# GpSimd makes two of the low parts of the first expert item, and the rows of the next item are asked for two pieces later

### What does this kernel compute?

```python
def swiglu(x, w_g, w_u, w_d):
    return (jax.nn.silu(x @ w_g) * (x @ w_u)) @ w_d

def moe_swiglu(x, w_router, b_router, w_g, w_u, w_d):
    logits = (x @ w_router).astype(jnp.float32) + b_router.astype(jnp.float32)
    top_v, top_i = lax.top_k(logits, TOP_K)
    top_w = jax.nn.softmax(top_v, axis=-1)
    combine = jnp.sum(jax.nn.one_hot(top_i, N_EXPERTS, dtype=jnp.float32) * top_w[..., None], axis=-2)
    combine = combine.astype(x.dtype)
    y = jnp.zeros_like(x)
    for e in range(N_EXPERTS):
        y = y + combine[..., e:e + 1] * swiglu(x, w_g[e], w_u[e], w_d[e])
    return y
```

### What does the change do?

GpSimd subtracts the high part of pieces 0 and 2 of the first item, ahead of its wait for the row numbers. VectorE no longer does piece 0 in the middle of the row-number arithmetic; it waits for the count `first_lo` and passes it on to `e_lo`. The order of its remaining work ahead of the first item is now piece 1, first half of the rows, piece 3, second half of the rows. In every item of the loop, ScalarE asks for the next item's rows at `p == 8`, not at `p == 6`.

```diff
+FIRST_POOL = (0, 2)
...
+        first_lo = sem("first_lo")
...
# ScalarE, in the loop over items
-                    if p == 6:
+                    if p == 8:
                         act.wait_ge(scattered, 16 * 2 * TT)
                         load_rows(j + 1)
...
# VectorE, router
             V.tensor_copy(tab[:, :], tabf[:, :]).then_inc(rt_tab, 1)
-            e_low(0, 0)
...
# VectorE, ahead of the first item
+            dve.wait_ge(first_lo, 1)
+            dve.sem_inc(e_lo, 1)
+            e_low(1, 0)
             xg_low_half(0, 0)
-            e_low(1, 0)
+            dve.wait_ge(first_lo, 2)
+            dve.wait_ge(e_lo, 2)
+            dve.sem_inc(e_lo, 1)
+            e_low(3, 0)
             xg_low_half(1, 0)
-            e_low(2, 0)
-            e_low(3, 0)
...
# GpSimd
                 G.tensor_tensor(xrl[tt], X[:, tt, :], xrh[tt], ALU.subtract).then_inc(xr_lo, 1)
+            for o in FIRST_POOL:
+                pool.wait_ge(e_hi, o + 1)
+                hi, lo = parts(o)
+                G.tensor_tensor(lo[:, :], raw_slot(o)[:, :], hi[:, :], ALU.subtract).then_inc(first_lo, 1)
             pool.wait_ge(rt_row, 1)
```

### What did one profiled run look like?

How to read it: one execution, slowest core, us unless ns; L and a number is a source line. 1 busy time by engine, 2 the same in 40 slices (tenths; PEclk the granted TensorE clock), 3 DMA queues, 4 the chain that set the end, 5 groups by cost and what they waited for, 6 DMA issues and landing times.

```text
span 1629.1 us, 20003 instructions
## 1 busy us (share of the span) xinstructions
PE 1584.0 (97%) x7315; PEld 1262.1 (77%) x7315; DVE 1141.4 (70%) x1335; ACT 792.5 (49%) x1083; POOL 180.9 (11%) x114
## 2 busy tenths in 40 slices
PE   8999999999999999999999999889999999999995
PEld 7877778888888888887777788667777777777773
DVE  6888836585343423278888576789988887888876
ACT  5344442253222322153444432667777777777762
POOL 0410004233000000003200043230000000000031
PEclk9999999999999999999999999999999999999998
DMA  5222222315444232212212235199999999999994
GB/s 212 78 91 78 77 92 103 104 65 199 160 188 164 91 129 91 103 66 91 90 66 78 78 117 203 56 376 394 367 393 368 368 375 400 360 367 373 368 402 187
DMA packets 133521, 324.52 MB, mean 199 GB/s; under 512 B 8188, under 2 KB 19836, under 8 KB 132944
## 3 DMA queue, kind: packets, MB, share of 16 engines
q1 hardware_dynamic: 124432, 290.27, 48.5%
q0 software_dynamic: 5872, 21.84, 3.3%
q10 hardware_dynamic: 3152, 11.54, 1.7%
HBM read 297.06 MB, written 27.26 MB: 199 GB/s over the span
## 4 chain that ended last, share of the span: by engine, by line
PE 91%; DVE 3%; DMA 2%; issue 1%; POOL 1%; ACT 1%; ACTq 0%; SPq 0%; DVEq 0%; POOLq 0%
PE bank L1535 15%; PE bank L1537 15%; PE bank L1536 15%; PE bank L1845 8%; PE bank L1847 8%; PE bank L1846 8%; PE bank L1574 4%; PE bank L1575 4%; PE bank L1573 4%; PE bank L1853 3%; PE bank L1813 1%; PE bank L1647 1%; PE bank L1660 1%; POOL item_rows L1484 1%; PE bank L1632 1%
## 5 line engine op out<-in xcount | busy, mean ns | idle before, releaser
L934 DVE TENSOR_TENSOR wlo<-raw,whi 128x1024 fp32r<-128x1024 f32 x170 | 239.8, 1414 | 206.8 <-ACT whi L583 206.4
L1535 PE MATMUL bank<-xth,whi 128*128 128x512 f32 (+1 forms) x976 | 381.3, 391 | 1.6 <-DVE wlo L934 1.6
L1536 PE MATMUL bank<-xtl,whi 128*128 128x512 f32 (+1 forms) x976 | 370.5, 380 | 0.0
L1537 PE MATMUL bank<-xth,wlo 128*128 128x512 f32 (+1 forms) x976 | 370.2, 379 | 0.0
L1164 DVE TENSOR_TENSOR ewlo<-eraw,ewhi 128x2048 fp32r<-128x2048 f32 x129 | 295.3, 2290 | 65.9 <-ACT ewhi L786 65.9
L786 ACT ACTIVATE ewhi<-eraw 128x2048 fp32r<-128x2048 f32 x129 | 246.4, 1912 | 43.0 <-PE bank L1847 43.0
L583 ACT ACTIVATE whi<-raw 128x1024 fp32r<-128x1024 f32 x170 | 178.6, 1051 | 136.7 <-PE bank L1575 123.8
L1535 PEld LDWEIGHTS bank<-xth,whi 128*128 128x128 f32 x976 | 183.9, 188 | 50.4 <-issue 8.5
L1536 PEld LDWEIGHTS bank<-xtl,whi 128*128 128x128 f32 x976 | 184.0, 188 | 36.8 <-issue 3.8
L1537 PEld LDWEIGHTS bank<-xth,wlo 128*128 128x128 f32 x976 | 183.8, 188 | 35.3
L1845 PE MATMUL bank<-ewhi,xgh 128*128 128x512 f32 (+1 forms) x440 | 169.6, 385 | 0.6 <-DVE xgl L1245 0.6
(11 more groups left out here) (300 smaller groups left out, 2376.1 us busy)
## 6 DMA issues: line engine op xcount, KB each, us to landing
eraw<-expert_gu SPq DMA_DIRECT2D x121, 1024.0 KB, 8.1
raw<-dense_w SPq DMA_DIRECT2D x170, 512.0 KB, 3.5
eraw<-expert_dn SPq DMA_DIRECT2D x44, 1024.0 KB, 9.7
eplain<-expert_dn SPq DMA_DIRECT2D x22, 768.0 KB, 10.9
item_rows<-zero POOLq DMA_DIRECT2D x8, 1024.0 KB, 4.6
rows<-item_rows ACTq DMA_DIRECT2D x10, 512.0 KB, 6.0
item_results<-yrows ACTq DMA_DIRECT2D x10, 512.0 KB, 6.8
lngb<-lnrow SPq DMA_DIRECT2D x3, 1024.0 KB, 5.5
```

Source lines behind the costliest of these rows:

```text
L934: V.tensor_tensor(wlo[:, g % SPL, :], raw[:, g % RAW, :], whi[:, g % SPL, :], ALU.subtract).then_inc(lo_done, 1)
L1535: mm(out, wh, xh, start=first, stop=False)
L1536: mm(out, wh, xl, start=False, stop=False)
L1537: return mm(out, wl, xh, start=False, stop=last)
```

### How long did it take before?

| what | value |
|---|---|
| time, median of 3 runs | 1631.32 us |
| lowest and highest run | 1630.09 and 1631.77 us |
| the profiled execution, its own time | 1630.92 us |
| its span in the trace | 1629.1 us |
| TensorE busy, share of the span | 1584.0 us, 97% |
| VectorE, ScalarE, GpSimd busy | 1141.4, 792.5, 180.9 us |
| share of TensorE in the chain of work that ended last | 91% |
| low part of an expert piece on VectorE (128x2048), mean | 2290 ns |
| high part of an expert piece on ScalarE (128x2048), mean | 1912 ns |
| rows of an item back from `item_rows`, median from issue to landing | 6.0 us |

### What did the forecast say?

TensorE, busy 97% of the span, was the bound, so only its stalls could be won: 5.7 - 1.5 = 4.2 us, about 3.3 after weighing a slow clock. Forecast 1628.0 us, range 1626.0 to 1630.4.

### Did it help?

Run time stayed within half a per cent, up by 0.46%.

The changed kernel is slower: 1638.20 us median of 6 runs, against 1630.95 us for the kernel before in the same series. The ratio is 1.0046, with a 95% interval from 1.0032 to 1.0060; it leaves out one of the six executions before, which took 3892.34 us. The profiled execution took 1638.6 us and its span is 1636.8 us (before: 1630.92 and 1629.1 us), so the span is 7.7 us longer.

The account below looks back on a forecast made before the run.

Parts of the forecast that it names:

- GpSimd works beside VectorE for free: First item, router: GpSimd's two subtractions, about 5.2 us a piece until about 1056, were charged only to the scatters' start.
- take 2.2 us off: Router's row-number arithmetic in the first item: the row numbers were to come 2.2 us earlier.
- the strongest way to the other side: GpSimd and VectorE slow each other; router and first pieces slip 5 us more; with slow clock about 1634 us; slower: 0.07.
- The gain from the later request: First item, fourth hidden block: ScalarE issues the tanh before waiting for scatters, saving TensorE's 3.3 us stall plus 2.4 us slow matmuls.
- The cost of the new order on VectorE: Ahead of piece 1: second half of rows waits behind piece 3, piece 1 starts about 1063, not 1059.3; net 1.5 us lost.
- 2.0 us for a hole that this covers: First item: TensorE's old 2.01 us stall for hidden rows, now covered, gives back 2.0 of the 3.7 us lost.
- slow matmuls behind it four in ten: Behind the new hole: the clock slows as at the old one, costing 2.4 us and leaving 1.7 won; four in ten.
- The scatters start 1 to 3 us later: Scatters on GpSimd behind its subtractions: start 1 to 3 us later than 1054.96, hidden by the request's new place.

### Why was the prediction wrong?

The prediction was 1628.0 us, within 1626.0 to 1630.4; the changed kernel took 1638.2 us, 7.3 us above the 1630.95 us of the kernel before. The main cause is that GpSimd's two subtractions hold up VectorE in the middle of the router. A conversion of 128x32 numbers took 4.07 us in place of 0.18 and a comparison 4.43 us in place of 0.19, each until the GpSimd subtraction beside it had ended, and TensorE got the router's first table, the sum of each token's two picks, 8.1 us later. With the same two pieces made by VectorE, and all else of the change kept, TensorE waited 0.30 us there in place of 8.41 us and the kernel took 1629.32 us, 1.0003 of the kernel before in that series (0.9993 to 1.0012).

**The step that failed: GpSimd works beside VectorE for free.** The sum charged GpSimd's 2 x 5.2 us only to the scatters behind it on GpSimd. The size was about right (9.0 us measured for both), but it lies on top of the router's chain on VectorE, where the sum changed nothing except to take 2.2 us off. The slowing of one engine by the other was named as the strongest way to the other side, at 5 us and 1634 us, with 0.07 for any slower result; the loss at that place was 8.1 us. That it is a hold by whole instructions and not shared speed is shown by the run that cut each subtraction into eight: the conversion fell to 0.27 us and no instruction waited for more than one slice of 0.73 us.

The trace before had this in it, ahead of the router, in the second layer's merge:

```profile
953.99 1.22 DVE L934 TENSOR_TENSOR wlo<-raw,whi 128x1024 fp32r<-128x1024 f32 x1
...
959.60 1.67 POOL L1471 TENSOR_TENSOR mrg<-mrg 128x512 f32<-128x512 f32 x1 [1.88 <-DVE mrg L1122]
...
960.04 2.32 DVE L934 TENSOR_TENSOR wlo<-raw,whi 128x1024 fp32r<-128x1024 f32 x1
```

A VectorE subtraction of 128x1024 takes 1.22 us at 953.99 us and 2.32 us at 960.04 us; in the second case a GpSimd addition had begun at 959.60 us and lasted to 961.27 us, and from there to the subtraction's end it is 1.1 us. The Trainium skill says it in "SBUF — State Buffer", section "Who interferes with whom": a VectorE instruction with two SBUF inputs, or in a 2-port mode, contends with a GpSimd instruction that reads SBUF, and whoever issues first has the shared pair of SBUF ports for the whole instruction while the other fully blocks. The 4.43 us and 0.19 us of the two comparisons, which have two inputs, agree with that. Whether the conversion, which has one input, ran in such a mode is shown by no run here; its 4.07 us show only that it was held.

**The gain from the later request, 3.3 + 2.4 = 5.7 us, was not to be had.** With the request moved alone the hole of 3.31 us became 0.38 us and the slow matmuls went, as forecast. But ScalarE then waited 2.41 and 3.50 us for weights, which the wait for the scatters had covered, while the DMA engines were full at 408 GB/s, and TensorE had new holes of 1.38 and 2.20 us. The first item came out 1.4 us shorter in the trace, and the time was 1.0009 of before (1.0000 to 1.0019), no gain. In the changed kernel the move did not act at all: with the request put back it took 1638.14 us and ScalarE still did not wait for the scatters, since it came to the request some 10 us later than in the kernel before (1088.43 us against 1078.26 us).

**The cost of the new order on VectorE, 1.5 us net, was about right.** The prediction had the second half of the rows wait for piece 3, so that piece 1 starts 3.7 us later, and took off 2.0 us for a hole that this covers; that is 1.7 us, not the 1.5 us it wrote, and the slip decides nothing. Piece 1 began 6.4 us after piece 0, 3.6 us more than before, by the path that was forecast. TensorE stopped ahead of it for 1.98 us, and matmuls ran 0.43 us apart on both sides of this hole, where the prediction had given slow matmuls behind it four in ten. With the second half of the rows put ahead of piece 3, the stretch from the logits to the end of the first item was 1.5 us shorter. The cost in an item that starts on time was not measured: no run has this order with an undisturbed router.

**The scatters start 1 to 3 us later.** They started 5.9 us later, because their row numbers come out of the router that was held up. It cost nothing: ScalarE waited for them in no run whose item started late, and the last one was issued 0.4 us earlier than before.

How the parts add up, from the logits on: 8.1 us at the router's first table, 9.5 us at piece 0, after the granted clock had fallen to 0.50 in the idle time, and 12.6 us at the first block of hidden rows, behind slow matmuls in pieces 0 and 1 and the hole of 1.98 us. The hole of 3.31 us and the slow matmuls of the kernel before do not come back, because the scatters and weights have landed when so late an item asks for them; that leaves 6.8 us at the end of the first item, of 7.7 us in the span.

### What carries over to other kernels?

Work given to GpSimd is not off the path if VectorE has short instructions on the path at the same time: look for the same pair of engines elsewhere in the trace, and compare the length of a VectorE instruction beside a GpSimd one with its length alone. Before counting a removed wait as a gain, look what the next wait behind it is; here it was one for weights, on DMA engines that were full, and it ended 3 us behind the wait for the scatters (1084.7 against 1081.6 us). A hole can cost more than its length, because slow matmuls followed some of them (3.31 us with about 2.4 us more behind it). They did not follow all: behind holes of 2.20 us, with the request moved alone, and of 2.01 us, in the kernel before, the matmuls ran at full speed.

### What did the hardware show?

The hold seems to go both ways: whichever engine begins first holds the other. In the changed kernel an indirect DMA issue on GpSimd took 2.36 us when it began while VectorE was in a piece subtraction (1062.28 us, beside 1061.48 to 1063.77 us), and 0.95 us when VectorE was idle (1064.94 us) or began its subtraction 0.11 us later (1072.71 us). In the kernel before, with VectorE busy nearly throughout, the issues took 1.90 to 2.86 us each behind the first. That a VectorE subtraction goes with slow scatter issue was not expected; no run here took VectorE's work away to test it by itself.

The granted clock fell to its lower level during the 8.41 us in which TensorE idled (0.58 from 1048 to 1052 us, 0.50 from 1052 to 1056 us). Matmuls 0.43 us apart also followed holes of 1.98 us (changed kernel), 2.65 us (VectorE makes the pieces) and 3.31 us (kernel before). They did not follow the hole of 2.01 us in the kernel before, which stood behind three pieces without a pause, that of 2.20 us with the request moved alone, or that of 1.69 us ahead of piece 1 with the request put back. So the length of the hole alone does not tell in these runs.
